# Two adjacent rows of an expert matrix on each partition

**Trace summary.** The page is one execution under the profiler, slowest core; times in us unless marked ns, Lnnn a source line. Parts: engine busy times, 40 slices in busy tenths (PEclk is TensorE's granted clock), DMA queues, the critical chain, the costliest instruction groups (busy, mean ns, idle before and its releaser), DMA issues.

```text
span 1221.1 us, 15007 instructions
## 1 busy us (share of the span) xinstructions
PE 1078.3 (88%) x5829; PEld 505.9 (41%) x5829; DVE 370.9 (30%) x667; ACT 186.5 (15%) x273; POOL 65.4 (5%) x30
## 2 busy tenths in 40 slices
PE   7967999968998999899989889988988898889897
PEld 6745879853333333333333233333332333333232
DVE  6999754762212121112122111212121212121212
ACT  5322533441001001100100010001000100010000
POOL 0673000310000000000000000000000000000000
PEclk9998999979999999999999999999999999999999
DMA  8430639748999999999999999999999999999996
GB/s 282 135 95 11 196 130 331 267 170 324 417 418 417 418 418 418 418 418 418 418 418 418 417 418 418 417 418 417 418 417 418 418 418 418 418 418 418 418 418 242
DMA packets 96629, 436.40 MB, mean 357 GB/s; under 512 B 8457, under 2 KB 26074, under 8 KB 63674
## 3 DMA queue, kind: packets, MB, share of 16 engines
q1 hardware_dynamic: 95512, 433.09, 88.7%
q10 hardware_dynamic: 1090, 2.96, 0.8%
HBM read 434.98 MB, written 1.05 MB: 357 GB/s over the span
## 4 chain that ended last, share of the span: by engine, by line
PE 50%; SPq 18%; DMA 16%; DVE 9%; issue 3%; ACT 3%; DVEq 0%; ACTq 0%
PE ps L892 20%; SPq L515 17%; DMA ring<-in_expert_w 15%; PE ps L923 11%; PE ps L945 3%; PE ps L871 3%; ACT shared L1200 2%; PE ps L585 2%; PE ps L587 2%; PE ps L586 2%; DVE ring L1362 1%; PE ps L902 1%; SPq L520 1%; DMA ring<-in_w_in 1%; PE ps L882 1%
## 5 line engine op out<-in xcount | busy, mean ns | idle before, releaser
L892 PE MATMUL ps<-ring,shared 128*64 128x512 f32 x2048 | 457.5, 595 | 27.7 <-DMA ring<-in_expert_w 27.7
L892 PEld LDWEIGHTS ps<-ring,shared 128*64 128x64 f32 x2048 | 142.6, 137 | 324.3 <-issue 234.5
L923 PE MATMUL ps<-ring,shared 128*64 128x512 f32 x1024 | 231.7, 606 | 11.4 <-ACT shared L1200 11.4
L1585 DVE TENSOR_SCALAR shared<-ps 128x512 f32<-128x512 f32 x32 | 22.1, 692 | 444.6 <-PE ps L892 444.6
L1210 ACT ACTIVATE shared<-shared 128x512 f32<-128x512 f32 x32 | 20.2, 631 | 773.0 <-DVE shared L1585 773.0
L923 PEld LDWEIGHTS ps<-ring,shared 128*64 128x64 f32 x1024 | 72.4, 139 | 152.1 <-issue 136.8
L1598 DVE COPY shared<-ps 64x512 f32<-64x512 f32 x32 | 21.8, 682 | 316.5 <-PE ps L923 316.5
L945 PE MATMUL ps<-shared 128*128 128x512 f32 x128 | 59.2, 605 | 12.5 <-DVE shared L1599 12.5
L871 PE MATMUL ps<-sel,shared 128*128 128x128 bf16 x816 | 52.7, 222 | 17.5 <-ACT shared L1200 16.2
L585 PE MATMUL ps<-u_parts,slot_parts 128*128 128x256 f32 x224 | 65.2, 291 | 1.2 <-DVE shared L1415 1.0
L586 PE MATMUL ps<-slot_parts 128*128 128x256 f32 x224 | 64.2, 286 | 0.0
(11 more groups left out here) (248 smaller groups left out, 849.0 us busy)
## 6 DMA issues: line engine op xcount, KB each, us to landing
ring<-in_expert_w SPq DMA_DIRECT2D x384, 1024.0 KB, 21.8
ring<-in_w_in SPq DMA_DIRECT2D x17, 1024.0 KB, 5.7
ring<-in_w_out SPq DMA_DIRECT2D x4, 1024.0 KB, 9.1
ring<-in_w_hyena_up SPq DMA_DIRECT2D x2, 1024.0 KB, 6.3
ring<-in_w_attn_up SPq DMA_DIRECT2D x4, 512.0 KB, 11.8
xh<-in_x SPq DMA_DIRECT2D x2, 512.0 KB, 3.9
out<-xh SPq DMA_DIRECT2D x4, 256.0 KB, 2.6
shared<-in_expert_b ACTq DMA_DIRECT2D x3, 256.0 KB, 4.3
```

The costliest lines, as they stand in the source:

```text
L892: mm = pe.matmul(hid[h * 64:(h + 1) * 64, b, :], cols[:, k, :], w[:, c * 512:(c + 1) * 512], start=False, stop=(k == 7), skip_group_check= ...
L923: mm = pe.matmul(ybk[h * 64:(h + 1) * 64, :], lhs, w[:, kk, wd * 512:(wd + 1) * 512], start=False, stop=(f == 7), skip_group_check=True)
```

**Starting point.**

| | before |
|---|---|
| time, median of 3 runs | 1223.16 us (1222.35 to 1225.41) |
| span of the profiled execution | 1221.1 us |
| TensorE matmul busy | 1078.3 us (88%) |
| share of the chain of work that ended last: TensorE, SyncE's DMA issues, DMA | 50%, 18%, 16% |
| expert weight transfers | 384 of 1024 KB, median 21.8 us from issue to landing |
| DMA rate in most slices of the span from 305 us on | 417 to 418 GB/s |

**Task.**

```python
def clamped_swiglu(h):
    x_glu, x_lin = h[..., ::2], h[..., 1::2]
    x_glu = jnp.minimum(x_glu, SWIGLU_LIMIT)
    x_lin = jnp.clip(x_lin, -SWIGLU_LIMIT, SWIGLU_LIMIT)
    return x_glu * jax.nn.sigmoid(SWIGLU_ALPHA * x_glu) * (x_lin + 1.0)
...
    def expert_block(args):
        xb, e = args
        hb = clamped_swiglu(xb @ w1[e] + b1[e])     # w1[e]: 1024 x 2048
        return hb @ w2[e] + b2[e]                   # w2[e]: 1024 x 1024
```

**Modification.** The eight chunks of the first matrix are loaded in four pairs. A pair is one 2 MB transfer into two neighbouring slots: partition p receives rows 2p and 2p+1 of 256 rows, which are adjacent in memory (16 KB). Of the second matrix a transfer is still 1 MB, but partition p receives rows 2p and 2p+1 (8 KB) in place of p and p+128. Which rows multiply which chunk follows: the gather takes every second column of the normalized tokens as its weights, and the turn of the activated result takes every second column too. A pair has a semaphore of its own, TensorE waits for it ahead of the pair's first chunk, and SyncE refills a pair once its second chunk has been used. The prefetch ahead of the loop is put in another order, with the pairs of slots (0,1), (2,3), (4,5), (6,7), (12,13), (14,15).

```diff
         def chunk_src(e, part):
 
             if part < 8:
-                src = expert_w1[0, ds(e, 1), P * part:P * part + P, :]
-                return src.rearrange("o p n -> (o p) n")
+                src = expert_w1[0, ds(e, 1), P * part:P * part + 2 * P, :]
+                return src.rearrange("o (p k) n -> p (o k) n", k=2)
             m = part - 8
             src = expert_w2[0, ds(e, 1), 2 * P * m:2 * P * (m + 1), :]
-            return src.rearrange("o (k p) n -> p (o k) n", k=2)
+            return src.rearrange("o (p k) n -> p (o k) n", k=2)
 
         def slot_dst(slot, part):
-            dst = ring[:, slot * SLOT:(slot + 1) * SLOT]
-            return dst if part < 8 else dst.rearrange("p (k n) -> p k n", k=2)
+            width = 2 if part < 8 else 1
+            return ring[:, slot * SLOT:(slot + width) * SLOT].rearrange("p (k n) -> p k n", k=2)
+
+        def paired(n):
+
+            return n % CHUNKS < 8
+
+        def loads_of(c):
+
+            if paired(c):
+                return pair_ld[c % NSLOT // 2], 2, sum(paired(m) for m in range(c % NSLOT // 2 * 2, c + 1, NSLOT))
+            return ld[c % NSLOT], 1, 1
...
-            wait_filled(sp, "gh3")
-            first(0)
             wait_filled(sp, "pv3")
             for n in range(17, 21):
                 load_unit(n)
-            first(7)
-            for c, g in ((1, "ga0"), (2, "ga1")):
-                wait_filled(sp, g)
-                first(c)
+            wait_filled(sp, "ga0")
+            first(0)
...
-            for c, g in ((8, "uh1"), (9, "uh3"), (4, "ua1"), (5, "ua3"), (3, "ua3")):
+            for c, g in ((8, "uh1"), (9, "uh3"), (4, "ua3"), (2, "ua3")):
                 wait_filled(sp, g)
                 first(c)
-            for c in (10, 11, 12, 15, 13, 14):
-                wait_unit_used(sp, max(n for n in range(len(UNITS)) if c in (UNIT_RAW[n], UNIT_HI[n % 2])))
+            for c in (10, 11, 12, 14):
+                for s in (c, c + 1)[:2 if paired(c) else 1]:
+                    wait_unit_used(sp, max(n for n in range(len(UNITS)) if s in (UNIT_RAW[n], UNIT_HI[n % 2])))
                 first(c)
 
             with sp.Fori(0, TURNS - 1) as it:
                 for c in range(GROUP * CHUNKS):
                     n = c + NSLOT
-                    wait_used(it * GROUP + c // CHUNKS, it * (GROUP * 10) + 10 * (c // CHUNKS), c % CHUNKS)
+                    if paired(n) and n % 2:
+                        continue
+                    last = c + paired(n)
+                    wait_used(it * GROUP + last // CHUNKS, it * (GROUP * 10) + 10 * (last // CHUNKS), last % CHUNKS)
                     sp.dma_start(slot_dst(n % NSLOT, n % CHUNKS),
-                                 chunk_src(it * GROUP + n // CHUNKS, n % CHUNKS)).then_inc(ld[n % NSLOT], 16)
+                                 chunk_src(it * GROUP + n // CHUNKS, n % CHUNKS)).then_inc(loads_of(n % 48)[0], 16)
...
-                            mm = pe.matmul(bank[:, k * P:(k + 1) * P], parts[:, a, t, kk * P:(kk + 1) * P],
+                            first_col = kk // 2 * 2 * P + kk % 2
+                            mm = pe.matmul(bank[:, k * P:(k + 1) * P], parts[:, a, t, first_col:first_col + 2 * P - 1:2],
                                            sel[:, t, :], start=(t == 0 and a == 0), stop=(t == 1 and a == 2))
...
-                    pe.wait_ge(ld[slot], nth[k])
+                    if k % 2 == 0:
+                        pe.wait_ge(pair_ld[slot // 2], nth[k])
...
-                    mm = pe.transpose(tbk[:, i * P:(i + 1) * P], hact[:, i // 2, (i % 2) * P:(i % 2 + 1) * P], ident)
+                    mm = pe.transpose(tbk[:, i * P:(i + 1) * P], hact[:, i // 2, (i % 2)::2], ident)
```

More of the change, by code:

```diff
@@ L341, in hybrid_block @@
         ld = [sem(f"slot_loaded{s}") for s in range(NSLOT)]
+        pair_ld = [sem(f"slot_pair_loaded{s}") for s in range(NSLOT // 2)]
         chunk_used = sem("chunk_used")
@@ L454, in first @@
             def first(c):
-                sp.dma_start(slot_dst(c, c % CHUNKS), chunk_src(c // CHUNKS, c % CHUNKS)).then_inc(ld[c], 16)
+                sp.dma_start(slot_dst(c, c % CHUNKS), chunk_src(c // CHUNKS, c % CHUNKS)).then_inc(loads_of(c)[0], 16)
             def wait_used(e, before, part):
@@ L513, in _ @@
                     n = c + NSLOT
-                    wait_used(it * GROUP + c // CHUNKS, it * (GROUP * 10) + 10 * (c // CHUNKS), c % CHUNKS)
+                    if paired(n) and n % 2:
+                        continue
+                    last = c + paired(n)
+                    wait_used(it * GROUP + last // CHUNKS, it * (GROUP * 10) + 10 * (last // CHUNKS), last % CHUNKS)
                     sp.dma_start(slot_dst(n % NSLOT, n % CHUNKS),
-                                 chunk_src(it * GROUP + n // CHUNKS, n % CHUNKS)).then_inc(ld[n % NSLOT], 16)
+                                 chunk_src(it * GROUP + n // CHUNKS, n % CHUNKS)).then_inc(loads_of(n % 48)[0], 16)
             for n in range((TURNS - 1) * GROUP * CHUNKS + NSLOT, NCH):
-                e, part = divmod(n - NSLOT, CHUNKS)
+                if paired(n) and n % 2:
+                    continue
+                e, part = divmod(n - NSLOT + paired(n), CHUNKS)
                 wait_used(e, 10 * e, part)
-                sp.dma_start(slot_dst(n % NSLOT, n % CHUNKS), chunk_src(n // CHUNKS, n % CHUNKS)).then_inc(ld[n % NSLOT], 16)
+                sp.dma_start(slot_dst(n % NSLOT, n % CHUNKS), chunk_src(n // CHUNKS, n % CHUNKS)).then_inc(loads_of(n % 48)[0], 16)
             sp.wait_ge(list_ready, 1)
@@ L527, in _ @@
                     sp.wait_ge(y_full, i + NE)
-                    for c in range(CHUNKS):
-                        sp.dma_start(slot_dst(c, c), chunk_src(e, c)).then_inc(ld[c], 16)
+                    for c in (0, 2, 4, 6, 8, 9, 10, 11):
+                        sp.dma_start(slot_dst(c, c), chunk_src(e, c)).then_inc(loads_of(c)[0], 16)
             for t in range(TT):
@@ L969, in _ @@
                     c0 = CHUNKS * j
-                    nth = [it * 48 + 16 * ((c0 + k) // NSLOT + 1) for k in range(CHUNKS)]
+                    nth = [it * (16 * loads_of(c0 + k)[1]) + 16 * loads_of(c0 + k)[2] for k in range(CHUNKS)]
                     e1 = it * GROUP + (j + 1)
@@ L1001, in _ @@
                     gather(0, 1, use + 1, i + (2 * TURNS + 2))
-                    nth = [i * 16 + 16 * (NCH // NSLOT + 1)] * CHUNKS
+                    nth = [i * 16 + 16 * (TURNS * loads_of(k)[1] + 1) for k in range(CHUNKS)]
                     hidden(0, 0, nth, i + (NE + 1), i + (NE + 2), use + 2, xg[:, 0, :, 0:SLOTS])
```

**Forecast.** Expert weight loads through full DMA engines were taken to bound the kernel from 280 us on; 22 us saved, less losses of about 1.7 and 1.94 us, left about 19 us: span about 1202, time 1204 us, range 1193 to 1218.

**After the run.** The kernel now needs 1.4% less time.

| | before | after |
|---|---|---|
| time, median of 4 runs each | 1223.01 us (1222.35 to 1225.41) | 1207.01 us (1204.93 to 1209.23) |
| ratio to before, 95% interval | | 0.9863 [0.9847, 0.9879] |
| span of the profiled execution | 1221.1 us | 1203.1 us |
| DMA rate, 400 to 640 us | 418 GB/s | 426 GB/s |
| share of the chain that ended last: TensorE, SyncE's DMA issues, DMA | 50%, 18%, 16% | 63%, 0%, 20% |

A forecast was written before the change was run, and what follows sets the result against it.

The forecast's parts named there:

- That the DMA engines set the end, and that the rate hangs on the run length: Expert weight loads from 280 us on: DMA engines full, 409 GB/s where 4 KB runs pass, 424 GB/s where 8 KB.
- The fixed time of a packet: Expert loads: about 11 ns fixed for each packet, from 160 ns (4 KB) and 309 ns (8 KB); 16 KB then 607 ns.
- the gain of the stream: Expert weight loads: 29.3 us an expert instead of 30.0, saving 22 us over the 30.7 experts' worth loaded after the first fill.
- The losses: First refill waits for two chunks, about 1.7 us; at the end two chunks are left to multiply, 1.94 us.
- That the prefetch order costs nothing: Before the expert loop the DMA engines stand empty for 10 us, so the later prefetch should cost nothing.
- The floor by TensorE: Expert loop: 28.4 us an expert without waiting, so 32 experts can't end before about 1186 us, span not before about 1190.
- The way to slower: Gather loading every second column: if its burst of 24 doubled, 29.9 us an expert, end about 1239 us; slower: 0.08.
- The way to half the gain: Expert loads: if 16 KB runs gain nothing over 8 KB, half of the gain stays, about 1214 us; no chance given.

**Why the prediction was right, and which term of it was off.**

The main cause of the 16 us is the length of the runs in the expert loads, that is, of the bytes adjacent in memory that go to one partition in one piece. From 285 us on the DMA engines are full, and the time of the last weights sets the end. With 8 KB and 4 KB runs they moved 418 GB/s, with 16 KB and 8 KB runs 426 GB/s. With the pairs, the semaphores and the prefetch order kept and the runs alone put back, the rate was 418 GB/s again and the time 1225.7 us, 1.0014 of before [0.9999, 1.0029]; with the long runs kept but cut into as many 1 MB transfers as before (even and odd partitions), it was 426 GB/s and 1209.3 us, 0.9891 [0.9868, 0.9915]. Long runs in the second matrix alone gave 1215.8 us, in the first alone 1217.5 us, both at 422 GB/s.

Times of the profiled executions, read from their chains of waits and DMA issues, show where the gain arose and what was given back (us; a refill is a transfer into a slot whose chunk the loop has used; the last part of the first matrix is taken as ready when TensorE starts on it):

| kernel | loop starts | first refill issued | last part of first matrix ready | end of span | refill to ready | ready to end |
|---|---|---|---|---|---|---|
| before | 277.27 | 279.20 | 1197.61 | 1221.1 | 918.4 | 23.5 |
| after | 275.01 | 278.65 | 1178.12 | 1203.1 | 899.5 | 25.0 |
| pairs, short runs | 275.91 | 279.56 | 1196.91 | 1222.0 | 917.4 | 25.1 |
| long runs in the second alone | 280.38 | 282.32 | 1191.90 | 1215.2 | 909.6 | 23.3 |
| long runs in the first alone | 277.57 | 281.22 | 1190.02 | 1215.3 | 908.8 | 25.3 |
| long runs, 1 MB, alternate partitions | 276.62 | 280.30 | 1180.37 | 1205.8 | 900.1 | 25.4 |

- That the DMA engines set the end, and that the rate hangs on the run length: right, by the runs above. The stream of weights became 18.9 us shorter; the second matrix alone gives 8.8 us of it and the first alone 9.6 us.
- The fixed time of a packet, estimated at 11 ns: right, with luck in it. The predicted packets of 160, 309 and 607 ns are 162, 313 and 613 ns in the trace, so 11 and 13 ns. But 160 and 309 came from two single stretches of 5 us, with 409 GB/s for 4 KB runs and 424 for 8 KB, while 4 KB in 162 ns on 16 engines is 405 GB/s and 8 KB in 313 ns is 419: both were read some 4 to 5 GB/s high, and the two errors cancelled. The stretch between the two showed 418 GB/s (busy times, granted clock, DMA share, GB/s):

```profile
660.00:665.00 5.00, 4.26 (x22) 1.73 (x24) 0.28 (x1) 0.59 (x1) 0.00 (x0) 1.00 1.04 418
```

  With 418 in place of 424 the same sum would have given 7 ns, and a gain of the stream of about 13 us. The Trainium skill, DMA: Bandwidth & Descriptors, "Why small descriptors are slow (HBM only)", tells of a fixed overhead of about 3 cycles for each packet inside the DMA engine. At the 850 MHz which the same page of the Trainium skill gives for the fabric that would be 3.5 ns, an estimate. That there is a fixed cost the packet times here bear out, but they show 11 to 13 ns, and they decide.
- The term that was mis-sized is the gain of the stream: 22 us forecast, 18.9 us measured. The forecast went from 30.0 to 29.3 us for the weights of one expert; their 12.58 MB at 418 and at 426 GB/s make 30.1 and 29.5 us. The fixed time isn't the reason. On each of the 16 engines an expert saves 32 x 11 ns in the second matrix and 32 x 13 ns in the first, 0.77 us, and over the 30.7 experts' worth that is loaded once the ring is first full that would even be 23.6 us. The step that fell short is the one from packet times to the rate: 18.9 us are 0.62 us an expert, 0.8 of the sum over the packets. The DMA share from 400 to 640 us is 1.02 before and 1.01 after, which says that the recorded packets overlap, and more so where they are short. A part of the fixed cost would then have been hidden already; no run isolates that.
- The losses were sized well. The first refill waits for two chunks: it was issued 3.64 us after the loop's start instead of 1.93, 1.7 us later as forecast. At the end 25.0 us follow the last part of the first matrix instead of 23.5, and 25.1 to 25.4 in all kernels with pairs: 1.5 us, forecast 1.94. In the profiled execution the first loss doesn't show in the end, because the loop started 2.3 us earlier. In the table the four kernels with this prefetch order started it at 275.0 to 277.6 us and the two with the old one at 277.3 and 280.4, each in one execution; whether the order has a part in that, or chance alone, is not shown. The difference of the two profiled spans closes: -18.9 + 1.5 - 0.55 (refill issued earlier) = -18.0 us.
- That the prefetch order costs nothing: right. The DMA engines stood nearly empty (share 0.10) from 270 to 280 us after the change too, and the first four experts took 113.9 us, against 113.6 us before.
- The floor by TensorE, 28.4 us for an expert: it held (113.9 us for four), and it was not reached. TensorE's waits for expert weights, all of them in the first product, fell from 27.7 to 17.4 us, and the chain that ended last is TensorE's for 63% of the span instead of 50%. So a still faster stream could win at most about those 17.4 us, as much again as this change, unless TensorE's own work becomes shorter. The lines of the first product before and after (busy us, mean ns of one, idle us just before them and what ended it):

```profile
L892 PE MATMUL ps<-ring,shared 128*64 128x512 f32 x2048 | 457.5, 595 | 27.7 <-DMA ring<-in_expert_w 27.7
L907 PE MATMUL ps<-ring,shared 128*64 128x512 f32 x2048 | 449.5, 593 | 17.4 <-DMA ring<-in_expert_w 17.4
```

- The way to slower, a gather at double its cost by taking every second column: it didn't come. The gather's bursts of 24 took 1.46 and 1.53 us as before, and its weight loads 99 ns on the mean in both kernels.
- The way to half the gain, 16 KB runs that win nothing over 8 KB (forecast for it: about 1214 us): it didn't come either. Long runs in the first matrix alone raised the rate from 418 to 422 GB/s. By the forecast's own terms this rival should have stood at about 1216 us, some 11 us from the second matrix less 3.6 us of losses.

The median came out 3 us above the forecast (1207 against 1204 us); the profiled execution was the fastest of the four.

**What to carry to other kernels.**

Where the page shows the DMA engines full over most of the span, the rate itself is worth a look: split the packet records by size, work out what a packet costs beside its bytes, and ask whether another order of rows over partitions makes runs twice as long. A sum over the rows is the same in any order, up to rounding, so a permutation can be paid for in the operand on the other side, here by a stride in the gather and in the turn, and not in the transfer. Here it was the run on one partition that counted, not whether a transfer was 1 or 2 MB. By the traces the larger transfers cost some 3 us, as the ring gives its room back later (1.7 us at the first refill) and the last arrival brings more work with it (1.5 us); the times alone can't tell this from nothing (pairs with short runs: 1.0014 of before [0.9999, 1.0029]).

**What the runs showed of the hardware that was not expected.**

- Transfers to 64 neighbouring partitions halved the rate. With every pair cut into partitions 0 to 63 and 64 to 127 the DMA share from 400 to 640 us stayed at 1.01, but the rate was 219 GB/s, and the kernel took 2062.7 us. The median packet took about twice as long, 1208 ns for 16 KB and 614 ns for 8 KB; the 8 KB packets are those of the second matrix, whose transfers to all 128 partitions stood in the queue between the halves, so most of these were slowed too. Cut into even and odd partitions it was 426 GB/s. The Trainium skill, SBUF — State Buffer, "Door 1: The DMA port swizzle", says that partitions 0 to 63 reach only 8 of the 16 ports through which DMA gets to SBUF, for at most about 218 GB/s against 436. The trace is near that, with 219 GB/s, though a third of the bytes in it went to all 128 partitions; the even and the odd partitions, which both reach all 16 ports by the map of that section, gave 426. What had not been reckoned with is that the whole queue fell to the rate of one half, although transfers to both halves and to all partitions were in flight; why it did, no run shows.
- A stride of two slowed one of the two weight loads that got it. The mean weight load of the turn (float32) took 140 ns before and 208 ns after; in the changed kernel with the turn put back to plain columns it took 140 ns, and in the kernel before with the turn's stride alone 207 ns. The gather's (bf16) stayed at 99 ns. A turn's burst grew from 0.67 to 0.76 us, some 3 us in all of TensorE's time over 32 experts; what of that reaches the end no run isolates. The turn's weight loads before and after:

```profile
L902 PEld LDWEIGHTS ps<-tab,shared 128*128 128x128 f32 x128 | 13.4, 140 | 34.6 <-ACT shared L1200 34.6
L917 PEld LDWEIGHTS ps<-tab,shared 128*128 128x128 f32 x128 | 17.7, 208 | 34.5 <-ACT shared L1215 34.5
```
